# Last down projection: root factor by token columns, norm weight on ScalarE, scaling by four tiles; FFN weight parts prepared earlier

### What does this kernel compute?

```python
h = rms_norm(x, pre_ffn_norm[l])
y = conv_ffn(h, ffn_up[l], ffn_conv_w[l], ffn_conv_b[l], ffn_down[l])
x = x + rms_norm(y, post_ffn_norm[l])

def rms_norm(x, w):
    xf = x.astype(jnp.float32)
    y = xf * lax.rsqrt(jnp.mean(xf * xf, axis=-1, keepdims=True) + EPS)
    return (y * w.astype(jnp.float32)).astype(x.dtype)

def conv_ffn(h, up, conv_w, conv_b, down):
    hid = causal_dwconv(h @ up.astype(h.dtype), conv_w, conv_b)
    gate, val = jnp.split(hid, 2, axis=-1)
    return (jax.nn.gelu(gate) * val) @ down.astype(h.dtype)
```

### What was edited?

In the FFN's opening, the fourth unit's high and low parts are prepared after square 5 and no longer after square 11. The first unit of the following group of units is prepared ahead of the last group of value columns, or at the end of the group before, and no longer at the group's own head. The reciprocal of `rstd` moves from behind the loop to the opening. In the end, GpSimd multiplies `x_back` by `rstd`. The sum over the features now has the squares as the stationary operand and one column of ones as the moving one, so that its result is a column of 128 tokens, one in each partition; root and reciprocal are taken of two such columns for each half, and two products with the identity spread the factor over all partitions again. ScalarE multiplies each tile by the norm weight, VectorE by the spread factor, four tiles at a time. Residual adds and stores go by pairs of tiles. `bm(a, 4)` repeats a tile four times by its access pattern.

```diff
@@ -234,7 +234,7 @@
...
         head_c = top.take("head_c", [128, 264])
-        credit = top.take("credit", [128, 16])
+        credit = top.take("credit", [128, 24])
         top.at = (top.at + 511) // 512 * 512
@@ -344,8 +344,8 @@
...
         H1, H2 = slice(0, S // 2), slice(S // 2, S)
-        POOL_TILES = range(0, 14, 2)
-        END_TILES = (*range(1, 14, 2), 14, 15)
+        END_ORDER = (0, 1, 4, 2, 5, 6, 3, 7)
+        mean_end, r_end = credit[:, 16:20], credit[:, 20:24]
         DOWN_LAST = 16 * (SEGS - 1)
@@ -507,15 +507,15 @@
...
             for k in range(8):
-                sp.wait_ge(sem("out_tiles"), 2 * k + 2)
+                sp.wait_ge(sem("out_tiles"), k + 1)
                 sp.dma_start(out[:, 2 * k:2 * k + 2, H1], y_acc[:, 2 * k:2 * k + 2, H1]).then_inc(sem("out_stored"), 16)
-            for n, t in enumerate(POOL_TILES):
-                sp.wait_ge(sem("out_pool"), n + 1)
-                sp.dma_start(out[:, t, H2], y_acc[:, t, H2]).then_inc(sem("out_stored"), 16)
-            for n, t in enumerate(END_TILES):
-                sp.wait_ge(sem("out_tiles"), 16 + n + 1)
-                sp.dma_start(out[:, t, H2], y_acc[:, t, H2]).then_inc(sem("out_stored"), 16)
-            sp.wait_ge(sem("out_stored"), 16 * (8 + 16))
+            for k in END_ORDER:
+                if k < 4:
+                    sp.wait_ge(sem("out_pool"), k + 1)
+                else:
+                    sp.wait_ge(sem("out_tiles"), 8 + k - 4 + 1)
+                sp.dma_start(out[:, 2 * k:2 * k + 2, H2], y_acc[:, 2 * k:2 * k + 2, H2]).then_inc(sem("out_stored"), 16)
+            sp.wait_ge(sem("out_stored"), 16 * (8 + 8))
@@ -601,13 +601,19 @@
...
                 pool.dma_start(x_back[:, 4 * k:4 * k + 4, :], x_spill2[:, 4 * k:4 * k + 4, :]).then_inc(sem("x_back"), 16)
+            pool.wait_ge(rstd_ready, 5)
+            pool.wait_ge(sem("x_back"), 128)
+            for t in range(16):
+                nc.gpsimd.tensor_tensor(x_back[:, t, :], x_back[:, t, :], rstd[:, :], ALU.mult).then_inc(sem("x_scaled"), 1)
             add_squares(6, range(14), H1)
...
             add_squares(7, range(14), H2)
-            for n, t in enumerate(POOL_TILES):
-                pool.wait_ge(sem("tile_scaled"), 52 + t + 1)
-                nc.gpsimd.tensor_tensor(y_acc[:, t, H2], y_acc[:, t, H2], x_back[:, t, H2], ALU.add).then_inc(sem("out_pool"), 1)
+            for k in range(4):
+                pool.wait_ge(sem("tile_scaled"), 24 + k // 2 + 1)
+                pool.wait_ge(sem("x_scaled"), 16)
+                nc.gpsimd.tensor_tensor(y_acc[:, 2 * k:2 * k + 2, H2], y_acc[:, 2 * k:2 * k + 2, H2],
+                                        x_back[:, 2 * k:2 * k + 2, H2], ALU.add).then_inc(sem("out_pool"), 1)
@@ -1361,13 +1367,29 @@
...
                     ffn_down(u + 8, 2 * i + e, e)
-            def sum_half(half, cols):
+            def sum_half(half):
+
+                def add(x, first, last):
+                    for c in range(2):
+                        tokens = slice(256 * half + 128 * c, 256 * half + 128 * c + 128)
+                        mm = pe.matmul(ps[:, half, c:c + 1], x[:, tokens], ones[:, 0:1], start=(first and c == 0),
+                                       stop=(last and c == 1))
+                    return mm
+
                 pe.wait_ge(sq_used, 96 + 16 * half + 14)
-                pe.matmul(ps[:, half, H1], ones, root[:, cols], start=True, stop=False)
+                add(root, True, False)
                 pe.wait_ge(sq_ready, 96 + 16 * half + 15)
-                pe.matmul(ps[:, half, H1], ones, squares[:, 0, cols], start=False, stop=False)
+                add(squares[:, 0, :], False, False)
                 pe.wait_ge(sq_ready, 96 + 16 * half + 16)
-                pe.matmul(ps[:, half, H1], ones, squares[:, 1, cols], start=False, stop=True).then_inc(sem("sq_summed"), 1)
+                add(squares[:, 1, :], False, True).then_inc(sem("sq_summed"), 1)
+
+            def spread_root(half):
+                pe.wait_ge(rstd_ready, 7 + half)
+                for c in range(2):
+                    mm = pe.matmul(ps[:, 3 - half, 128 * c:128 * c + 128],
+                                   r_end[:, 2 * half + c:2 * half + c + 1].broadcast_to([128, 128]), ident,
+                                   start=True, stop=True)
+                mm.then_inc(sem("r_spread"), 1)
@@ -1388,8 +1410,11 @@
...
                             if (half, q, j) == (1, 0, 1):
-                                sum_half(0, H1)
-                sum_half(1, H2)
+                                sum_half(0)
+                            if (half, q, j) == (1, 0, 3):
+                                spread_root(0)
+                sum_half(1)
+                spread_root(1)
@@ -1896,7 +1921,8 @@
...
                 for s in range(8):
-                    step_hi(u, pairs, s)
+                    if s:
+                        step_hi(u, pairs, s)
                     b = s // 5
@@ -1914,6 +1940,7 @@
...
                         round_values(seg, 1, par_)
+                step_hi(u + 4, pairs + 2, 0)
@@ -1925,7 +1952,7 @@
...
                 square(80 + t, X[:, t, :])
-                if t == 11:
+                if t == 5:
                     step_hi(U_FFN, U_FFN // 2, 3)
@@ -1938,6 +1965,7 @@
...
             A(f_gate[:, :, :], f_gate[:, :, :], ACT.Gelu_apprx_tanh).then_inc(sem("f_gelu"), 1)
+            step_hi(U_FFN + 8, (U_FFN + 8) // 2, 0)
             round_values(0, 1, 0)
@@ -1950,11 +1978,10 @@
...
-            def end_root(half, cols):
+            def end_root(half):
                 act.wait_ge(sem("sq_summed"), 8 + half)
-                A(root[:, cols], ps[:, half, H1], ACT.Sqrt, bias=eps_c, scale=1.0 / D).then_inc(root_ready, 1)
-
-            step_hi(N_UNITS - 4, (N_UNITS - 4) // 2, 0)
+                A(mean_end[:, 2 * half:2 * half + 2], ps[:, half, 0:2], ACT.Sqrt, bias=eps_c, scale=1.0 / D).then_inc(root_ready, 1)
+
@@ -1966,9 +1993,11 @@
...
                     A(squares[:, n % 2, cols], y_acc[:, t, cols], ACT.Square).then_inc(sq_ready, 1)
-                    if n == 19:
-                        end_root(0, H1)
-            end_root(1, H2)
+                    if n == 31:
+                        end_root(1)
+                    A(y_acc[:, t, cols], y_acc[:, t, cols], ACT.Identity, scale=par("post_ffn", t)).then_inc(sem("y_gained"), 1)
+                    if n == 17:
+                        end_root(0)
@@ -2838,7 +2867,8 @@
                 for s in range(8):
-                    step_lo(u, s)
+                    if s:
+                        step_lo(u, s)
                     if s % 2:
@@ -2858,23 +2888,25 @@
...
                                         ALU.add).then_inc(down_free, 1)
+                step_lo(u + 4, 0)
...
                 add_square(t)
-                if t == 11:
+                if t == 5:
                     step_lo(U_FFN, 3)
...
             step_lo(U_FFN, 4)
+            V.reciprocal(rstd[:, :], rstd[:, :]).then_inc(rstd_ready, 1)
             dve.wait_ge(sem("sq_summed"), 7)
...
             V.reciprocal(root[:, :], root[:, :]).then_inc(rstd_ready, 1)
-            dve.wait_ge(rstd_ready, 5)
+            dve.wait_ge(rstd_ready, 6)
             ffn_take_first(2, 0, hid)
@@ -2885,6 +2917,7 @@
...
             ffn_take_first(7, 2, hid_b)
+            step_lo(U_FFN + 8, 0)
             ffn_group(0, 1, 1, 0, hid=hid_b)
@@ -2894,7 +2927,6 @@
...
                 order.leave((SEGS - 1) // 2)
-            V.reciprocal(rstd[:, :], rstd[:, :]).then_inc(rstd_ready, 1)
@@ -2905,52 +2937,42 @@
...
-            def scale_y(half, t, cols, r):
-                V.scalar_tensor_tensor(out=y_acc[:, t, cols], in0=y_acc[:, t, cols], scalar=par("post_ffn", t), in1=r,
-                                       op0=ALU.mult, op1=ALU.mult).then_inc(sem("tile_scaled"), 1)
-
-            def add_x(half, t, cols):
-                dve.wait_ge(sem("tile_scaled"), 36 + 16 * half + t + 1)
-                V.tensor_tensor(y_acc[:, t, cols], y_acc[:, t, cols], x_back[:, t, cols], ALU.add).then_inc(sem("out_tiles"), 1)
-
-            dve.wait_ge(sem("x_back"), 128)
-            dve.wait_ge(rstd_ready, 6)
+            def scale_y(half, g, cols):
+                dve.wait_ge(sem("y_gained"), 16 * half + 4 * g + 4)
+                dve.wait_ge(sem("r_spread"), half + 1)
+                V.tensor_tensor(y_acc[:, 4 * g:4 * g + 4, cols], y_acc[:, 4 * g:4 * g + 4, cols], bm(ps[:, 3 - half, H1], 4),
+                                ALU.mult).then_inc(sem("tile_scaled"), 1)
+
+            def add_x(half, k, cols):
+                dve.wait_ge(sem("tile_scaled"), 20 + 4 * half + k // 2 + 1)
+                dve.wait_ge(sem("x_scaled"), 16)
+                V.tensor_tensor(y_acc[:, 2 * k:2 * k + 2, cols], y_acc[:, 2 * k:2 * k + 2, cols],
+                                x_back[:, 2 * k:2 * k + 2, cols], ALU.add).then_inc(sem("out_tiles"), 1)
+
+            def end_inverse(half):
+                dve.wait_ge(root_ready, 8 + half)
```

(42 more changed lines are left out.)

### What did one profiled run look like?

The page is one execution under the profiler, slowest core; times in us unless marked ns, Lnnn a source line. Parts: engine busy times, 40 slices in busy tenths (PEclk is TensorE's granted clock), DMA queues, the critical chain, the costliest instruction groups (busy, mean ns, idle before and its releaser), DMA issues.

```text
span 2805.1 us, 34010 instructions
## 1 busy us (share of the span) xinstructions
PE 2759.4 (98%) x14052; PEld 2257.4 (80%) x14052; DVE 1493.9 (53%) x1791; ACT 828.8 (30%) x872; POOL 180.8 (6%) x167
## 2 busy tenths in 40 slices
PE   7999999999999999999999999999999999999997
PEld 6777777887888788788788888888888888888886
DVE  5556567763545554523855453544445454545458
ACT  4336255633412332322422221212212121212212
POOL 4002000340000000011100000000000000000004
PEclk9999999999999999999999999999999999999999
DMA  5125311452222221232322222222222322222242
GB/s 198 70 76 195 114 61 61 151 184 90 97 90 90 75 76 47 84 127 106 121 104 96 99 91 105 91 105 91 94 102 90 106 90 103 92 93 103 91 165 76
DMA packets 44400, 287.60 MB, mean 103 GB/s; under 512 B 5152, under 2 KB 9376, under 8 KB 10448
## 3 DMA queue, kind: packets, MB, share of 16 engines
q1 hardware_dynamic: 39616, 260.06, 25.9%
q0 software_dynamic: 4336, 24.84, 2.3%
q10 hardware_dynamic: 288, 0.43, 0.0%
HBM read 268.54 MB, written 16.78 MB: 102 GB/s over the span
## 4 chain that ended last, share of the span: by engine, by line
PE 94%; DVE 4%; ACT 1%; issue 0%; DMA 0%; DVEq 0%; SPq 0%; ACTq 0%
PE ps L1337 10%; PE ps L1339 10%; PE ps L1338 10%; PE ps L642 10%; PE ps L644 10%; PE ps L643 9%; PE ps L1355 5%; PE ps L1354 5%; PE ps L1353 5%; PE ps L1233 1%; PE ps L1232 1%; PE ps L1234 1%; PE ps L824 1%; PE ps L823 1%; PE ps L822 1%; PE ps L962 1%
## 5 line engine op out<-in xcount | busy, mean ns | idle before, releaser
L1407 ACT ACTIVATE w_hi<-raw 128x2048 fp32r<-128x2048 f32 x227 | 434.5, 1914 | 1169.6 <-PE ps L1339 475.4
L1983 DVE TENSOR_TENSOR w_lo<-raw,w_hi 128x2048 fp32r<-128x2048 f32 x228 | 528.2, 2317 | 472.1 <-ACT w_hi L1407 462.3
L642 PE MATMUL ps<-h_hi,w_hi 128*128 128x512 f32 x1216 | 494.4, 407 | 15.7 <-DVE h_lo L1988 15.7
L1337 PE MATMUL ps<-h_hi,w_hi 128*128 128x512 f32 x1280 | 498.5, 389 | 3.2 <-issue 2.3
L1339 PE MATMUL ps<-h_hi,w_lo 128*128 128x512 f32 x1280 | 498.0, 389 | 0.0
L1338 PE MATMUL ps<-h_lo,w_hi 128*128 128x512 f32 x1280 | 498.0, 389 | 0.0
L644 PE MATMUL ps<-h_hi,w_lo 128*128 128x512 f32 x1216 | 475.6, 391 | 0.0
L643 PE MATMUL ps<-h_lo,w_hi 128*128 128x512 f32 x1216 | 475.4, 391 | 0.0
L642 PEld LDWEIGHTS ps<-h_hi,w_hi 128*128 128x128 f32 x1216 | 229.0, 188 | 74.5 <-issue 27.7
L1337 PEld LDWEIGHTS ps<-h_hi,w_hi 128*128 128x128 f32 x1280 | 240.3, 188 | 55.0 <-issue 4.0
L1339 PEld LDWEIGHTS ps<-h_hi,w_lo 128*128 128x128 f32 x1280 | 240.3, 188 | 50.0
(11 more groups left out here) (444 smaller groups left out, 3000.6 us busy)
## 6 DMA issues: line engine op xcount, KB each, us to landing
raw<-weights SPq DMA_DIRECT2D x232, 1024.0 KB, 4.8
x_spill<-X POOLq DMA_DIRECT2D x8, 1024.0 KB, 7.1
X<-x_in SPq DMA_DIRECT2D x4, 1024.0 KB, 11.1
x_res<-x_in SPq DMA_DIRECT2D x4, 1024.0 KB, 7.7
x<-X POOLq DMA_DIRECT2D x4, 1024.0 KB, 4.7
x_res<-x SPq DMA_DIRECT2D x4, 1024.0 KB, 7.9
X<-x_spill POOLq DMA_DIRECT2D x4, 1024.0 KB, 9.3
x_back<-x_spill POOLq DMA_DIRECT2D x4, 1024.0 KB, 8.9
```

Of the source, the lines that this page charges most:

```text
L642: pe.matmul(o, w_hi[:, s % 2, w], h_hi[:, t, :], start=(t == 0), stop=False)
L1337: pe.matmul(o, w_hi[:, s % 2, w], h_hi[:, t, :], start=(t == 0), stop=False)
L1407: A(w_hi[:, slot, :], raw[:, slot, :], ACT.Copy).then_inc(w_hi_ready, 1)
L1983: V.tensor_tensor(w_lo[:, slot, :], raw[:, slot, :], w_hi[:, slot, :].bitcast(F32), ALU.subtract).then_inc(w_ready, 1)
```

### What were the times without the change?

| | us |
|---|---|
| median of 3 runs | 2806.55 (2806.11 to 2806.92) |
| the profiled execution, its time | 2806.98 |
| the profiled execution, its span | 2805.1 |
| TensorE busy | 2759.4 (98% of the span) |
| VectorE busy | 1493.9 (53%) |
| ScalarE busy | 828.8 (30%) |
| GpSimd busy | 180.8 (6%) |

### What happened to the run time?

About level: a run takes 0.38% less time than it did.

The changed kernel takes 2795.49 us (median, 2794.76 to 2796.14) against 2806.33 us of the kernel before (2805.36 to 2806.92): 10.8 us less, a ratio of 0.9962 with a 95% interval of 0.9951 to 0.9973.

What follows compares the result with a forecast made beforehand. TensorE bounds the kernel up to its last product, then a serial chain. Opening 2.8, stalls 3, small products -1.2 and tail 3.6 sum to some 8.2 us less, hence 2798.3 us, range 2794 to 2802.5.

Steps and rivals of the forecast that it cites:

- The opening: FFN's opening: most of TensorE's waits for low weight parts (2.8 us, 0.9 us more just behind) go; taken as 2.8 us.
- The moved 3.35 us reciprocal: Reciprocal of `rstd`, moved to the FFN's opening: its 3.35 us fall into idle time of VectorE.
- The stalls in the last projection's first half: First token half of the last projection: about 3 us of TensorE stalls go, 2.8 seen as waits for `y_acc` sums.
- its two causes: Last projection's first half: the 3.35 us reciprocal at its front, and a VectorE residual scaling behind each added tile.
- The small products: Last projection: column sums and spreading of the factor put back about 1.2 us on TensorE.
- The tail: Serial chain behind the last product: narrow factor, fewer scalings, shared adds, slightly larger last store; 3.6 us less.
- The time to the first scaling: Tail, from the last add: 5.4 us before; two-element steps and four more products afterwards, about 3.3 us.
- the scalings: Tail: 16 scalings taking 6.36 us become four of about 1.15 us each.
- The four last adds: Tail, VectorE's residual adds: about 3 us before, four of 0.6 us each afterwards.
- GpSimd's adds: Tail: four pair adds, each about 1.45 us, ending at the same time as VectorE's adds.
- a larger last store: End of the tail: a slightly larger last store, given no size of its own, counted within the 3.6 us less.
- The strongest way to a slower kernel: Last projection: late GpSimd residual scalings (about 23 us) delay sums of squares, TensorE waits; 2814 us; slower at all 0.03.

### Why was the prediction right?

The forecast was 2798.3 us, 8.2 less than before, within 2794 to 2802.5 us; measured were 2795.49 us, 10.8 less. The main cause is threefold: TensorE's waits for weight parts around the FFN's opening (4.1 us: with them put back the kernel took 2799.91 us), its stalls behind VectorE in the first half of the last projection (3.5 us: the kernel before with its 3.35 us reciprocal moved to the opening and its residual scalings moved to GpSimd took 2802.94 us, 3.7 less), and the serial chain behind the last product (3.5 us by the traces, in which single steps were exchanged). Against these stand 0.5 us of new small products. All three were foreseen, each to within 1.3 us. The forecast gain came out 2.6 us too low because it took too little for the opening and the stalls and too much for the small products; in the tail its misses cancelled, which is luck.

- **The opening, forecast 2.8 us, measured 3.5 to 4.1.** Earlier preparation of weight parts was to remove most of TensorE's waits for them. The waits for low parts, 2.8 us at the opening and 0.9 us behind it, went down to 0.6 us. With only this part put back the changed kernel took 2799.91 us, 6.7 us under the kernel before and not 10.8, so the part is worth 4.1 us, and the waits of 2.8 and 0.9 us were back. By the stamps of the two traces the stretch is 3.5 us shorter. The mechanism held; the forecast kept back 0.9 of the 3.7 us of waits, and no more than 0.6 were left. The moved 3.35 us reciprocal did fall into idle time: before the change VectorE stood for 4.5 us there, waiting for the sum of squares.
- **The stalls in the last projection's first half, forecast 3, measured 3.5, all there were.** The forecast measured the interval from the start of the 3.35 us reciprocal, 50.2 us; from the stage's first product it is 51.0. Less 46.1 of products and 1.1 of the sum 3.8 us are left, and the starts of TensorE's products show 3.5 of them as stalls in three places; the other 0.3 us are there when no stall is left, too; they lie mainly between the last product and its add. The forecast gave no shares to its two causes. The reciprocal moved alone brought 1.9 us of this stage (2804.78 us in all), the residual scalings' move to GpSimd 1.5 more (2802.94 us).
- **The small products, forecast 1.2 us against, measured 0.5.** The sum by columns took 1.26 us on TensorE where the wide one took 1.10, and the spreading 0.36. In proportion this is the term that was most wrong, and the forecast named no row for it: a weight load is shown with 0.19 us in the trace, yet the small products follow each other in about 0.1 us.
- **The tail, forecast 3.6 us, measured 3.5.** From the last add to the end 18.2 us became 14.7. The sum is right by luck, as its terms were not. The time to the first scaling is 2.9 us (forecast 3.3), and the scalings take 4.5 us (forecast 4.6). The four last adds were forecast at 2.4 us and took 3.9. While GpSimd was adding, VectorE's lasted 1.04 and 1.75 us; the two after GpSimd had ended lasted 0.68, and with all adds on VectorE and GpSimd idle each lasted 0.69 us, one every 0.60. GpSimd's adds did not end with VectorE's, as forecast, but 1.8 us sooner. Two things made up for it: the 0.4 us up to the first scaling, and the time behind the last add, for which the forecast allowed about 0.9 us more (what its terms leave over, as a larger last store), while it measured 3.5 us before and 3.4 after.

  By parts, the tail became 2.5 us shorter up to the first scaling (1.5 from the two-element root and reciprocal, as the kernel with the wide ones in their place showed, 0.9 from less leftover first-half work), 1.7 in the scalings (0.8 from four instructions for sixteen, 1.0 from the norm weight on ScalarE, by the kernel that scaled tile by tile and took 2797.49 us), and 0.7 longer in adds and stores.
- **The strongest way to a slower kernel did not come.** The fear was that GpSimd's residual scalings would run late and make its sums of squares late. The sixteen took 26.2 us (forecast 23), but they began at 2703.3 us and ended at 2729.5, and GpSimd's next instruction, the first sum of squares, came only 8.1 us later:

```profile
2703.28 26.25 POOL L607 TENSOR_TENSOR x_back<-x_back,rstd 128x512 f32<-128x512 f32 x16 [12.69 <-DMA x_back<-x_spill]
...
2737.63 1.83 POOL L532 TENSOR_TENSOR root<-squares 128x256 f32<-128x256 f32 x1 [8.10 <-ACT squares L1995]
```

By the Trainium skill, page "SBUF — State Buffer", section "Who interferes with whom", a VectorE instruction with two SBUF inputs contends with a GpSimd instruction that reads SBUF, and one with at most one SBUF input, outside the modes that use both of VectorE's ports, does not. The traces agree: the adds of `y_acc` and `x_back`, both in SBUF, took 1.04 and 1.75 us beside GpSimd's adds and 0.69 without them, and the scalings whose factor lies in PSUM took 1.21 us either way.

The terms, by stamps of the two profiled executions: 3.5 at the opening and in the loop, 3.0 in the last projection (3.5 less 0.5), 3.5 in the tail, with unrounded terms 9.9 of the 10.8 us between the two spans. The other 0.9 us lies ahead of the opening in unchanged code; of four other executions of the same code one shows it and three don't. The medians of all runs differ by 10.8 us as well. By the medians the opening has 4.1 us and the two moves for the last projection 3.7; what is left, 3.0 us, is as much as the 3.5 of the tail less 0.5 of small products. So the trace gives the opening some 0.6 us less than the medians do, within the 0.7 us by which that stretch differs between executions.

### What carries over to other kernels?

Where one engine is the limit over a long stretch, a wait of 2 us ahead of it is worth its full length, as nothing later took it up here; look for it where the stages meet. At an end with a serial chain, make its steps narrow (a reciprocal of 2 elements in place of 256) and lay the second engine's work beside those instructions of the first that have an operand in PSUM: here GpSimd's adds lengthened only the VectorE instructions with both operands in SBUF. Work that is only left over from the stage before, by the program's order, must be counted in the chain: a lighter engine doesn't remove it.

### What did the runs show of the hardware?

A reciprocal on VectorE takes 3.35 us for 128 by 512, 1.75 us for 128 by 256 and 0.17 us for 128 by 2 elements, where a product or a sum of 128 by 512 takes 0.69 us. Stores of one tile (128 KB) left at 262 GB/s at the end of the kernel before, one about every 0.5 us, although VectorE made a tile in 0.34; stores of two tiles ran at 382 GB/s:

```profile
2802.00:2803.00 1.00, 0.00 (x0) 0.00 (x0) 0.00 (x0) 0.00 (x0) 0.00 (x0) 0.50 0.75 262
```

Whether larger stores alone would have ended the kernel before sooner was not tried; from the last add's end to the span's end it is 3.5 us before and 3.4 us after, so the higher rate did not shorten that last step.
